# A stream of 256 weight slabs in HBM: slab by slab, or partition by partition

## Chip, cores and metric

One Trainium2 chip, all 8 cores. Every core runs the same program on its own inputs. The metric is the device time of the slowest core in microseconds, for one launch. The cores don't talk to each other.

## What is computed

One layer of a two-branch token mixer over 256 latent tokens with 256 context tokens ahead of them, D_MODEL 2048, all in fp32. Cut to what matters here:

```
shift, scale, gate = split(silu(c) @ w_ada + b_ada, 3)
h_ctx = rms_norm(ctx) * (1 + scale_c) + shift_c
h_x   = rms_norm(x)   * (1 + scale)   + shift
(a_q, a_i, a_ff, a_fb, a_g, b_q, b_k, b_v, b_rf, b_rb, b_g, m_a, m_b) = split(h @ w_in)
o_a = bidirectional gated scan of 16 heads of 128, raster order, from the context's last state
o_b = bidirectional gated scan of 4 heads of 256 x 512, column order, from the context's last state
y = sigmoid(m_a) * (gated_norm(o_a) @ w_pa) + sigmoid(m_b) * (gated_norm(o_b) @ w_pb)
x = x + gate * (y @ w_out)
return rms_norm(x, final_norm_g)
```

The weights (w_ada, w_in, w_pa, w_pb, w_out) are what is large: every core reads nearly all of them once, 256 MB.

## The kernel before

Each core owns 32 of the 256 latent tokens and computes their output rows. What it needs of the other tokens (keys, decays) it computes itself, so it reads all key and gate weights, and the layout of the work is the same on every core.

**The stream.** All weights are packed on the host in the order in which they are used, as one tensor `weights` of 256 slabs. A slab is 128 partitions x 2048 fp32 numbers, 8 KB a partition, 1 MB in all. Two kinds of slab alternate by a list `STREAM` that is worked out ahead. "M" slabs are the moving operand of matmuls for the core's own 32 tokens (L722, L709 and L700; the helper `group_unit`). "K" slabs (40) hold two half slabs of key or gate weights; ScalarE rounds each half to fp32r (`w_hi`, L1055), VectorE takes the rest (`w_lo`, L1304), and TensorE multiplies both with the hidden states of all 512 tokens in three passes (L907 to L909, and L924 to L926).

**The slots.** SyncE alone issues the stream. For each slab n the table `PLACES`, also worked out ahead, gives a slot in SBUF and what must have been used before the slot may be filled again. There are 7 slots (`RING`) from the start; later on other regions serve as slots too, when what lay in them is no longer needed: 8 in `raw_late`, and some in `a_state` and `b_state`. SyncE goes through the slabs strictly in order: wait until the slot is free (L591 for an M slab, L593 for a K slab, L595 to L603 for the others), then issue one DMA of the whole slab (L606), which adds 16 to the slot's semaphore when it has landed. Ahead of the stream SyncE issues the four DMAs of the tokens (1 MB each, L585), behind it the two of the output.

```
sp.dma_start(raw[slot][:, :], w_d[n]).then_inc(raw_here[slot], 16)
```

GpSimd issues the small transfers (constants, masks, rows of gains) on a queue of its own. The readers wait in `arrived` (L521) for the count of their slot.

**The order of the work.** First the modulation (32 M slabs, 128x256 matmuls), in four quarters, between which the B branch's keys start. From about 180 us on, 40 steps: each takes one K slab and two to five M slabs with it, and VectorE, ScalarE and GpSimd do the scans' decays and scores beside them. Then a last part in which the A branch's weighted sums alternate with M slabs (L747, L757 and L700), and at the end the slabs of `pa` and `out`, which have nothing beside them. `STREAM`, `PLACES` and all waits go by the slab's number alone, and nothing in them depends on where a slab lies in memory.

Of the kernel before, what the change touches and what calls it, by code (L numbers as in the profile page):

```python
# [18 lines left out]
P = 128  # L19
# [31 lines left out]
UNIT = 2048  # L51
# [71 lines left out]
STREAM, USED_UP = [], []  # L123
# [200 lines left out]
def build_program():  # L324
    nc = bass.Bass("TRN2", target_bir_lowering=False, dynamic_dma_scratch_size=1024)

    def dram(name, shape, dt=F32, kind="ExternalInput"):
        return nc.dram_tensor(name, list(shape), dt, kind=kind).ap()

    w_d = dram("weights", (len(STREAM), P, UNIT))  # L330
    x_d = dram("tokens", (TILES, P, D))
    cc_d = dram("cond_cols", (P, 2 * KT))
    b_col_d = dram("ada_bias_cols", (P, 2 * KT))
# [18 lines left out]
    with ExitStack() as stack:  # L352
        def sb(name, shape, dt=F32, on=stack):
            return on.enter_context(nc.sbuf_tensor(name, list(shape), dt))

        def sem(name):
            return stack.enter_context(nc.semaphore(name))
# [22 lines left out]
        raw = [sb(f"raw{i}", [P, UNIT]) for i in range(RING)] + raw_late  # L380
# [110 lines left out]
        raw_here = [sem(f"raw_here{i}") for i in range(WIDE + 1)]  # L491
# [41 lines left out]
        def bank_filled(eng, key):  # L533
            bank, before = USE[key]
            eng.wait_ge(bank_done[bank], before + 1)
            return ps[bank]
# [45 lines left out]
        @block.sync  # L582
        def _(sp):
            for t in range(TILES):
                sp.dma_start(xs[:, t, :], x_d[t]).then_inc(x_here[t], 16)  # L585
            for n, (slot, _, content) in enumerate(PLACES):
                if content is not None:

                    was, j = content
                    if was == "M":  # L590
                        sp.wait_ge(m_used, j + 1)  # L591
                    elif was == "K":
                        sp.wait_ge(lo_done, 2 * j + 2)  # L593
                    elif was == "V":
                        bank_filled(sp, ("lev", j))  # L595
                    elif was == "G":
                        bank_filled(sp, ("gM", j))
                    elif was == "S":
                        sp.wait_ge(sc_done if j else sc_ready, 1)
                        if j:  # L600
                            sp.wait_ge(sc_low_done, TILES - 1)
                    elif was == "L":
                        sp.wait_ge(tail_sum, j + 1)  # L603
                    else:
                        bank_filled(sp, ("gaT", j))
                sp.dma_start(raw[slot][:, :], w_d[n]).then_inc(raw_here[slot], 16)  # L606
            for half in range(2):
                sp.wait_ge(out_ready, half + 1)
                at = slice(half * (CH // 2), (half + 1) * (CH // 2))
                sp.dma_start(out_d[:, at], m_tmp[:, at]).then_inc(out_saved, 16)  # L610
            sp.wait_ge(out_saved, 32)
# [1221 lines left out]
def program():  # L1833
    if "nc" not in _PROGRAM:
        _PROGRAM["nc"] = build_program()
    return _PROGRAM["nc"]
# [125 lines left out]
```

## Time and profile before

| | |
|---|---|
| Median of 3 runs | 896.29 us (894.16 to 898.68) |
| Profiled execution, its own time | 888.85 us |
| Its span, first to last instruction, slowest core | 887.3 us (cores 867.8 to 887.3) |
| PE busy | 804.4 us, 91% |
| DVE, ACT, POOL busy | 423.3, 258.0, 58.2 us |
| DMA moved | 277.45 MB, 313 GB/s on average |

PE is TensorE, DVE is VectorE, ACT is ScalarE, POOL is GpSimd, SP is SyncE. The DMA share is the mean busy share of the core's 16 DMA engines. "PEclk" is the granted TensorE clock as a share of 2.4 GHz. A wait is told from the side of the waiting engine, with what released it.

### The profile page before, as it was taken

How to read it: one execution, taken by the hardware profiler on the slowest of the kernel's cores; microseconds unless marked ns; L12 is line 12 of the kernel's file. 1: busy time of each engine (PE TensorE's matmuls, PEld its weight loads, DVE VectorE, ACT ScalarE, POOL GpSimd, SP SyncE). 2: the span in 40 equal slices, each digit the busy share in tenths (PEclk: the TensorE clock that was granted, in tenths of full speed). 3: DMA queues.
4: the chain of work that ended last, by engine and by line, in shares of the span. 5: the costliest groups of instructions: out<-in, count | busy, mean ns of one | idle time of the engine just before them, and what ended most of it. 6: DMA issues, size and time to landing. Idle time of an engine off the chain costs nothing.

```text
span 887.3 us, 15770 instructions; the slowest of 8 cores (867.8 to 887.3 us)
## 1 busy us (share of the span) xinstructions
PE 804.4 (91%) x5709; PEld 558.2 (63%) x5709; DVE 423.3 (48%) x972; ACT 258.0 (29%) x420; POOL 58.2 (7%) x64
## 2 busy tenths in 40 slices
PE   0769999888899999999999999999999978999784
PEld 0437666544576777768777777777778745777220
DVE  1233453446758678776544435434466555222001
ACT  4534232276766112121223222221233211110100
POOL 3000010022212000000000000000000044000000
PEclk9979999989988888889999999999999987888775
DMA  8999999899977797889999999998999999999995
GB/s 260 344 345 340 330 331 335 290 333 341 342 266 242 245 303 258 256 272 300 342 345 340 293 311 327 346 344 294 326 335 347 309 301 338 347 340 330 332 345 183
DMA packets 39211, 277.45 MB, mean 313 GB/s; under 512 B 4752, under 2 KB 5088, under 8 KB 5856
## 3 DMA queue, kind: packets, MB, share of 16 engines
q1 hardware_dynamic: 37728, 272.91, 91.8%
q0 software_dynamic: 1264, 3.53, 1.2%
q8 instruction: 47, 0.77, 0.4%
q14 instruction: 28, 0.23, 0.1%
q10 hardware_dynamic: 144, 0.02, 0.0%
HBM read 276.17 MB, written 0.26 MB: 312 GB/s over the span
## 4 chain that ended last, share of the span: by engine, by line
PE 78%; DMA 8%; DVE 5%; ACT 3%; issue 2%; DVEq 2%; ACTq 1%; POOL 0%; SPq 0%; POOLq 0%
PE bank L722 14%; PE bank L924 12%; PE bank L925 12%; PE bank L926 12%; DMA raw_late<-weights 4%; PE bank L907 3%; PE bank L709 3%; PE bank L908 3%; PE bank L909 3%; DMA xs<-tokens 2%; PE bank L757 2%; PE bank L700 2%; DMA raw<-weights 2%; PE bank L747 2%; PE bank L742 2%
## 5 line engine op out<-in xcount | busy, mean ns | idle before, releaser
L924 PE MATMUL bank<-h_hi,w_hi 128*128 128x512 f32 (+1 forms) x512 | 195.1, 381 | 0.0
L925 PE MATMUL bank<-h_lo,w_hi 128*128 128x512 f32 (+1 forms) x512 | 191.9, 375 | 0.0
L926 PE MATMUL bank<-h_hi,w_lo 128*128 128x512 f32 (+1 forms) x512 | 191.9, 375 | 0.0
L1055 ACT ACTIVATE w_hi<-raw 128x1024 fp32r<-128x1024 f32 x78 | 82.3, 1057 | 274.1 <-PE bank L926 195.9
L1304 DVE TENSOR_TENSOR w_lo<-raw,w_hi 128x1024 fp32r<-128x1024 f32 x78 | 94.8, 1223 | 130.8 <-ACT w_hi L1055 130.4
L924 PEld LDWEIGHTS bank<-h_hi,w_hi 128*128 128x128 f32 x512 | 101.9, 199 | 13.7 <-issue 3.8
L926 PEld LDWEIGHTS bank<-h_hi,w_lo 128*128 128x128 f32 x512 | 101.3, 198 | 10.6
L925 PEld LDWEIGHTS bank<-h_lo,w_hi 128*128 128x128 f32 x512 | 101.4, 198 | 9.9
L722 PE MATMUL bank<-raw,h_own 128*32 128x512 f32 x576 | 71.9, 620 | 0.5 <-DMA raw<-weights 0.5
L709 PE MATMUL bank<-raw,small 128*32 128x256 f32 x512 | 35.2, 413 | 32.2 <-DMA raw<-weights 32.2
L907 PE MATMUL bank<-h_hi,w_hi 128*128 128x512 f32 x128 | 54.3, 424 | 0.0
L908 PE MATMUL bank<-h_lo,w_hi 128*128 128x512 f32 x128 | 52.0, 406 | 0.0
L909 PE MATMUL bank<-h_hi,w_lo 128*128 128x512 f32 x128 | 51.5, 402 | 0.0
L709 PEld LDWEIGHTS bank<-raw,small 128*32 128x32 f32 x512 | 15.7, 115 | 47.5 <-issue 40.7
L722 PEld LDWEIGHTS bank<-raw,h_own 128*32 128x32 f32 x576 | 16.4, 111 | 38.3 <-issue 38.3
L722 PE MATMUL bank<-raw,e_state 128*32 128x512 f32 x192 | 30.7, 738 | 4.9 <-DMA raw<-weights 4.9
L907 PEld LDWEIGHTS bank<-h_hi,w_hi 128*128 128x128 f32 x128 | 25.3, 198 | 13.2 <-issue 8.2
L669 POOL DMA_DIRECT2D e_state<-rows x4 | 2.2, 541 | 443.1 <-DVEq L1710 177.3
L1272 ACT ACTIVATE w_hi<-bank 128x512 fp32r<-128x512 f32 x16 | 9.6, 597 | 69.9 <-PE bank L757 69.9
L909 PEld LDWEIGHTS bank<-h_hi,w_lo 128*128 128x128 f32 x128 | 25.3, 198 | 5.8
L908 PEld LDWEIGHTS bank<-h_lo,w_hi 128*128 128x128 f32 x128 | 25.3, 198 | 4.7
L647 POOL TENSOR_TENSOR a_state<-a_state,b_state 128x512 f32<-128x512 f32 x16 | 21.2, 1346 | 101.2 <-ACT b_state L1174 101.2
(268 smaller groups left out, 1038.1 us busy)
## 6 DMA issues: line engine op xcount, KB each, us to landing
raw<-weights SPq DMA_DIRECT2D x211, 1024.0 KB, 13.6
b_state<-weights SPq DMA_DIRECT2D x24, 1024.0 KB, 15.3
raw_late<-weights SPq DMA_DIRECT2D x17, 1024.0 KB, 22.5
xs<-tokens SPq DMA_DIRECT2D x4, 1024.0 KB, 13.8
a_state<-weights SPq DMA_DIRECT2D x4, 1024.0 KB, 20.1
e_state<-rows POOLq DMA_DIRECT2D x5, 256.0 KB, 8.1
e_state<-level_masks_b POOLq DMA_DIRECT2D x1, 448.0 KB, 7.4
b_state<-decay_weights POOLq DMA_DIRECT2D x6, 64.0 KB, 10.6
```

The costliest lines, as they stand in the source:

```text
L647: pool.tensor_tensor(fB[n % 2], fB[n % 2], zab[n % 2], ALU.add).then_inc(lf_ready, 1)
L700: mm = pe.matmul(bank[j * OWN:(j + 1) * OWN, i * P:(i + 1) * P], g_a[kt % SUMS][:, head * OWN:(head + 1) * OWN], w[:, head * P:(head + 1) ...
L709: mm = pe.matmul(bank[j * OWN:(j + 1) * OWN, 0:B_DK], lhs, w[:, at + j * B_DK:at + (j + 1) * B_DK], start=k == 0, stop=k == KT - 1)
L722: mm = pe.matmul(bank[j * OWN:(j + 1) * OWN, :], lhs, w[:, j * CH:(j + 1) * CH], start=kt == 0, stop=kt == KT - 1)
L907: pe.matmul(dst, hi, h_hi[:, kt, :], start=i == 0, stop=False)
L908: pe.matmul(dst, hi, h_lo[:, kt, :], start=False, stop=False)
L909: mm = pe.matmul(dst, lo, h_hi[:, kt, :], start=False, stop=i == KQ - 1)
L924: pe.matmul(dst, hi, h_hi[:, kt, first_slot:SLOTS], start=kt == 0, stop=False)
L925: pe.matmul(dst, hi, h_lo[:, kt, first_slot:SLOTS], start=False, stop=False)
L926: mm = pe.matmul(dst, lo, h_hi[:, kt, first_slot:SLOTS], start=False, stop=kt == KT - 1)
L1055: act.activation(w_hi[half][:, :], w[:, half * (UNIT // 2):(half + 1) * (UNIT // 2)], ACT.Copy).then_inc(hi_done, 1)
L1304: dve.tensor_tensor(w_lo[half][:, :], raw[slot][:, half * (UNIT // 2):(half + 1) * (UNIT // 2)], w_hi[half][:, :].bitcast(F32), ALU.subtra ...
```

## The change

The tensor `weights` goes from (slab, partition, 2048) to (partition, slab, 2048). On the host it is transposed; on the chip SyncE reads slab n as 128 rows of 8 KB, one from each partition's block of 256 x 8 KB = 2 MB. Before, the same 128 rows lay side by side in one piece of 1 MB. The slab's place in SBUF, the order and the waits are as they were.

```diff
-    w_d = dram("weights", (len(STREAM), P, UNIT))
+    w_d = dram("weights", (P, len(STREAM), UNIT))
...
-                sp.dma_start(raw[slot][:, :], w_d[n]).then_inc(raw_here[slot], 16)
+                sp.dma_start(raw[slot][:, :], w_d[:, n]).then_inc(raw_here[slot], 16)
...
-            "weights": stream,
+            "weights": np.ascontiguousarray(stream.transpose(1, 0, 2)),
```

## Rows read from the trace of the kernel before

**Rows 1.** The cores: span and mean granted TensorE clock.

```profile
core 0: 887.3 us, clock 0.904
...
core 5: 867.8 us, clock 0.955
```

**Rows 2.** The page, core 0: busy time of the engines; DMA in 40 equal slices.

```profile
PE 804.4 (91%) x5709; PEld 558.2 (63%) x5709; DVE 423.3 (48%) x972; ACT 258.0 (29%) x420; POOL 58.2 (7%) x64
...
DMA  8999999899977797889999999998999999999995
GB/s 260 344 345 340 330 331 335 290 333 341 342 266 242 245 303 258 256 272 300 342 345 340 293 311 327 346 344 294 326 335 347 309 301 338 347 340 330 332 345 183
```

**Rows 3.** DMA queues: packets, MB, share of 16 engines over the span.

```profile
q1 hardware_dynamic: 37728, 272.91, 91.8%
q0 software_dynamic: 1264, 3.53, 1.2%
q8 instruction: 47, 0.77, 0.4%
q14 instruction: 28, 0.23, 0.1%
```

**Rows 4.** Core 0 by stretch: length, then each engine's busy time, PEclk, DMA share, GB/s.

```profile
0.00:25.00 25.00, 0.15 (x4) 0.18 (x8) 2.28 (x11) 11.38 (x14) 7.69 (x16) 1.00 0.87 276
25.00:58.00 33.00, 22.46 (x230) 12.64 (x230) 11.75 (x24) 16.24 (x29) 0.00 (x0) 0.87 1.00 339
58.00:180.00 122.00, 114.82 (x864) 78.31 (x854) 50.10 (x101) 36.99 (x58) 5.28 (x9) 0.98 0.97 327
180.00:300.00 120.00, 109.60 (x660) 72.74 (x660) 81.71 (x252) 77.37 (x142) 22.24 (x18) 0.86 0.91 306
300.00:440.00 140.00, 140.00 (x902) 103.83 (x901) 96.42 (x188) 28.93 (x40) 1.07 (x2) 0.86 0.86 277
440.00:560.00 120.00, 118.75 (x789) 89.06 (x791) 54.28 (x127) 29.42 (x44) 0.54 (x1) 1.00 0.97 325
560.00:720.00 160.00, 160.00 (x1118) 120.57 (x1114) 83.11 (x189) 39.70 (x56) 7.24 (x7) 1.00 0.97 330
720.00:820.00 100.00, 92.32 (x837) 67.43 (x828) 38.23 (x72) 12.69 (x23) 13.63 (x11) 0.80 0.98 330
```

**Rows 5.** Waits of SyncE: us in total, times, longest.

```profile
SPq L591 <- PE bank L722: 477.7, 129, 16.3
SPq L591 <- PE bank L709: 130.6, 39, 15.2
SPq L591 <- PE bank L700: 59.9, 15, 4.6
```

**Rows 6.** Waits of TensorE for slabs: us in total, times, longest.

```profile
PE bank L709 <- DMA raw<-weights: 32.2, 5, 24.9
...
PE bank L722 <- DMA raw<-weights: 5.4, 4, 1.8
```

**Rows 7.** The chain that ended last, at its last slab: start us, us, what.

```profile
846.47 31.69 DMA raw_late<-weights
```

**Rows 8.** The stream's issues by tile (duration ns min/median/max), and their landing.

```profile
raw<-weights SPq DMA_DIRECT2D x211, 1024.0 KB, 13.6
...
L606 SPq DMA_DIRECT2D raw<-weights x211: 327/328/3433, 3.8 to 842.3; - x106
...
DMA to landing us min/median/max: 6.3/14.0/35.4
```

**Rows 9.** Rates of 1 us slices, 600 to 640 us.

```profile
GB/s 311 352 303 360 336 336 401 385 238 320 434 336 16 0 90 344 344 344 352 295 246 311 180 295 303 328 319 328 320 360 311 369 295 311 352 270 393 279 418 369
```

**Rows 10.** Core 0 by short stretches near the end, columns as in rows 4.

```profile
840.00:845.00 5.00, 5.00 (x44) 1.40 (x38) 0.00 (x0) 0.00 (x0) 0.00 (x0) 0.81 1.00 339
870.00:875.00 5.00, 3.55 (x16) 0.46 (x16) 0.00 (x0) 0.00 (x0) 0.00 (x0) 0.50 0.99 359
```

## The prediction

> **What bounds the kernel now.** I read the cores first: they end between 867.8 and 887.3 us, at granted TensorE clocks of 0.904 to 0.955 [rows 1], so no core stands apart and what follows is read on the slowest, core 0. The page's head comes next: PE is busy 804.4 us, 91% of the span [rows 2], which alone looks like a kernel bound by TensorE. The DMA line beside it says otherwise: in 30 of 40 slices the engines are busy nine tenths or more, and the best slices all stop at 340 to 347 GB/s [rows 2]. By queue, the one that carries the weights takes 91.8% of 16 engines' span, and all four together 91.8 + 1.2 + 0.4 + 0.1 = 93.5% [rows 3]. So two resources are close to their bound at once, and the kernel changes hands between them.
>
> Which one holds in which stretch is told by the windows [rows 4]: from 25 to 180 us and from 440 to 820 us the DMA share is 0.97 to 1.00; only from 180 to 440 us does it fall to 0.91 and 0.86, where PE is busy 110 of 120 and 140 of 140 us. The waits tell the same from both ends. SyncE waits for TensorE to free a slot 477.7 + 130.6 + 59.9 = 668.2 us [rows 5]; that is not a stall of the transfers, because the ring holds 7 slabs and a slab lands 13.6 us after its issue (median), which is 4.3 slabs of 3.13 us (below), so the queue still has work while SyncE waits. TensorE waits for slabs only 32.2 + 5.4 = 37.6 us (and a few tenths more), 24.9 of it for the very first one [rows 6]. Summed, the DMA engines have 6.5% of 887.3 us, 57.7 us, without work. About 13 of that lie at the ends: 3.2 us in the first 25 us (share 0.87) and 9.5 us after the last slab, which the last chain piece on it puts at 846.47 + 31.69 = 878.2 us [rows 4, 7]. The other 45 us are pauses in which all slots are full. That is all the slack there is against a slower stream.
>
> **The change part by part.** It alters one thing, where the rows lie. The order of the slabs, the slots, the semaphores and every instruction stay. Each slab still goes to 128 partitions of 8 KB.
>
> 1. *Packets, issue, bytes.* 37728 packets on the weight queue are 260 slabs (256 of weights, 4 of tokens) x 144, plus 2 output transfers x 144; 144 is 128 rows and 16 small ones. So a slab is already moved as 128 packets of one row each, though its rows lie side by side [rows 3, 8]. Splitting the slab in memory therefore takes away no longer packet, and I cost this at nothing. An issue takes SyncE 327 to 328 ns, against 3.1 us of transfer [rows 8]; were it twice as long it would hide under SyncE's own 668 us of waiting. If that cover went, 256 x 0.33 = 84 us would lie on the queue, but only if SyncE were the bound.
>
> 2. *The price of a row.* Before, the 128 rows of a slab fill 1 MB without a gap. After, row p starts p x 256 x 8 KB = p x 2 MB further on, so all 128 rows have the same address but for the bits from 2 MB up, and the next slab lies only 8 KB beside it. No row of the trace shows such a transfer. The engine time per byte now is 0.918 x 16 x 887.3 us / 272.91 MB = 47.8 us per MB, or, over the span, 814.5 us for 260 slabs, 3.13 us each. The weights' part is 814.5 x 256/260 = 802.0 us. Call f the factor on it.
>
> From below: f = 1, the memory does not care. Below nothing is not excluded: single slices of 1 us reach 434 GB/s, and in the 40 us around them others stay near 340 [rows 9], so something other than the engines sets the usual rate, and another placement could ease it.
>
> From above: a slab that lands quickest needs 6.3 us from its issue [rows 8]. If rows that collide made the slabs follow one another without overlap, each would cost that: f = 6.3/3.13 = 2.0.
>
> Between these, the nearest rows of reads from places that are not next to each other are the two instruction queues: 47 packets, 0.77 MB, 0.4% is 56.8/0.77 = 73.7 us per MB, f = 1.54 (1.35 to 1.74 for the rounding of 0.4); 28 packets, 0.23 MB, 0.1% is 14.2/0.23 = 61.7 us per MB, f = 1.29, with 0.1 rounded so coarsely that it says little [rows 3]. They read scattered pieces of 16 and 8 KB while the stream runs beside them. They differ from this change in their targets, so this is a loose analogy. I take 1.545, the firmer of the two and near the middle of the bounds.
>
> 3. *What becomes of the waits.* A slab would then take 802.0 x 1.545/256 = 4.84 us. TensorE's mean work on a slab is 804.4/256 = 3.14 us, so the stream is late everywhere. The pauses of the DMA engines go (45 us of slack are used up at f = 1 + 45/802 = 1.056), SyncE's waits for slots go, and TensorE, ACT and DVE wait for slabs instead; everything they do hides under the transfers but the ends.
>
> The sum: 802.0 x 1.545 = 1239.1 us, plus tokens and output 12.5, plus the three other queues 1.7% x 887.3 = 15.1, plus the ends 12.7, is 1279.4 us of span. The profiled execution took 888.85 us for a span of 887.3, so 1.55 us lie around it: 1281 us. That is against 888.85; the median of the three runs is 896.29, 0.8% above. Part of that gap is TensorE's clock, behind which a stream of this length would not stand, so I add nothing for it.
>
> *A rule weighed against this.* The trace's own full rate is about 345 GB/s, and f = 1.545 means 272.91/1.279 ms, about 213 GB/s on average. The Trainium skill (DMA: Bandwidth & Descriptors, Latency and other measured facts) reports copies between memory tensors of 128 rows of 16 KiB: 207 GB/s per direction at a row pitch of 512 KiB, 164 at 2 MiB, 103 at 4 MiB, and 214 once the pitch is padded by 4 KiB. Applied as an absolute rate, an estimate from that page is 272.91 MB/164 = 1664 us and the same small terms, about 1705 us; as a proportion, 214/164 = 1.30, it would be 802 x 1.30 + 41.9, about 1086 us. No run here shows either yet, and its copies also write with that pitch, which these loads do not.
>
> **The rivals.**
>
> *A: the rows collide fully.* Rows equal in all lower address bits are served one after another, and slabs do not overlap. Price 256 x 6.3 + 12.5 + 15.1 + 12.7 + 1.6 = 1655 us. For it: the sustained rate stops at about 345 GB/s [rows 2] though single slices reach 434 [rows 9], so something outside the engines already limits it, and it has nothing to spare. Against it: several slabs are in flight, 8 KB apart, and the engines can drift apart. The page of the Trainium skill named above states a loss of this size.
>
> *B: the memory does not care (not slower).* Rows stay 8 KB in one piece, packets are the same in number and size, and an 8 KB row may be long enough to pay for the jump. Then nothing moves: 896 us. It decides as long as f stays below about 1.005; above that the stretches whose DMA share is 0.97 to 1.00 pass the loss on, and above 1.056 all of it. For it: rows 3 and 8, which show the row as the unit already, at the full rate.
>
> *C: mild loss.* f = 1.29, the other instruction queue: 802.0 x 1.29 + 41.9 = 1076 us.
>
> *D: TensorE slows itself.* While it waits for slabs at the end (870 to 875 us) its granted clock is 0.50, the lower level of 1.2 GHz, with 3.55 of 5 us busy; at 840 to 845 us, always busy, it is 0.81 [rows 10]. If every wait did this throughout, TensorE's work would be 804.4 x 0.904/0.50 = 1454 us and it would be the bound again: with its first wait and the end, about 1490 us. Against it: a TensorE that is always busy is granted more again, as at 840 us, and the ring lets it catch up. I think the stream stays the bound.
>
> *E: faster.* The new placement spreads the reads better. What can be won is TensorE's waits other than the first, 37.6 - 24.9 = 12.7 us [rows 6]: 896.3 - 12.7, about 884 us, as the tokens ahead of the first slab are not touched.
>
> **How the numbers follow.** Within 0.5% is about what a measurement of this kernel can tell from no change. Chances: forecast (f from 1.39 to 1.72, 1157 to 1420 us) 0.33; between A and the forecast, D among it (1420 to 1700) 0.17; beyond that 0.07; C (901 to 1157) 0.17; B 0.20; E 0.06. Slower is 0.33 + 0.17 + 0.07 + 0.17 = 0.74, same 0.20, faster 0.06. The forecast's own range is 1157 to 1420 us. The whole range begins at B's lower edge, 891 us, because B is too likely to leave out, and ends at A with the DMA's pauses of 45 us kept, 1655 + 45 = 1700 us. It leaves out 0.13.
>
> **What would show it.** Right: the same packets and megabytes, the DMA share 0.97 or more in every stretch at a flat rate near 215 GB/s, slabs landing some 1.5 times as late, SyncE's waits for TensorE mostly gone and waits for weights on TensorE, ACT and DVE of hundreds of us, PE busy a little longer than 804 us through a lower clock. Tokens at the start and the small transfers as quick as now. Wrong: a rate still at 340 GB/s (B); all 16 engines busy at 165 to 175 GB/s (A); a rate well under the engines' with idle DMA between, and PE always busy at 0.5 (D); more packets than 37728, which would mean that the row is cut differently, and that my point 1 failed.

## The result, and the profile after

The changed kernel takes 2034.8 us (median of 4 runs, 2028.4 to 2038.9) beside 895.6 us (4 runs, 894.2 to 898.7) of the kernel before: a ratio of 2.269, 95% interval 2.261 to 2.278. The cores end between 2019.8 and 2037.1 us, so no core stands apart. In some executions, whatever the kernel, the cores of one die take some per cent longer at a lower granted clock; three of e1's ten runs below (948 to 954 us) were such, and the ratios given with an interval leave them out. Below is the page of the slowest, core 7: first the busy times, then granted clock, DMA share and rate in 40 slices, then the queues.

```profile
PE 1016.7 (50%) x5709; PEld 644.4 (32%) x5709; DVE 420.1 (21%) x972; ACT 255.7 (13%) x420; POOL 57.2 (3%) x64
...
PEclk9666776666677677677676767767767768755555
DMA  9979999999999999989999999999999999999997
GB/s 174 135 136 124 132 139 137 135 126 133 136 137 148 127 136 138 135 143 137 136 138 132 136 133 131 133 138 136 138 130 136 139 141 139 134 140 142 142 140 105
DMA packets 39211, 277.45 MB, mean 136 GB/s; under 512 B 4752, under 2 KB 5088, under 8 KB 5856
...
q1 hardware_dynamic: 37728, 272.91, 97.4%
```

Against [rows 2, 3]: the same 37728 packets and 272.91 MB, but the rate is flat at 124 to 148 GB/s from the second slice to the last but one, where it was 242 to 347. The DMA share looks as healthy as before, even healthier. With the same packets and bytes, a share that rises while the rate falls says that an engine also counts as busy while its packet waits, so share and rate have to be read together: the engine time per MB went from 47.8 to 0.974 x 16 x 2037.1/272.91 = 116.3 us. The stream's part is 0.974 x 2037.1 - 12.5 (tokens and output, priced as before) = 1971.6 us, 7.70 us a slab against 3.13: f = 1971.6/802.0 = 2.46.

Who waits now, on TensorE and on SyncE (us in total, times, longest):

```profile
PE bank L722 <- DMA raw<-weights: 357.4, 77, 7.6
PE bank L709 <- DMA raw<-weights: 220.3, 34, 34.1
PE bank L924 <- DVE w_lo L1304: 189.6, 25, 9.1
```

```profile
SPq L591 <- PE bank L722: 840.1, 122, 18.5
SPq L591 <- PE bank L709: 370.2, 40, 24.3
SPq L593 <- DVE w_lo L1304: 308.3, 31, 17.8
```

The last of these before, which stood beside [rows 5]:

```profile
SPq L593 <- DVE w_lo L1304: 31.7, 12, 11.7
```

TensorE waits hundreds of us for M slabs, and for the halves of K slabs behind ACT and DVE, where it had 37.6 us of such waits for M slabs [rows 6] and none for `w_lo` at L924. SyncE's waits for slots did not go, they doubled: 1518.6 us against 668.2 [rows 5] + 31.7. A ring of 7 slots that is always full of outstanding transfers makes its issuer wait for the reader too: the next slot comes free only when the slab in it, which is the one that arrived last, has been used. Such a wait doesn't tell who is the bound; the wait of the reader does. The landing does as well, here the stream's DMAs from issue to landing:

```profile
DMA to landing us min/median/max: 30.1/57.6/96.6
```

Seven slabs of 7.7 us are 54 us: what a slab mostly waits for is the six ahead of it. The median was 14.0 us before [rows 8].

### The profile page after: what moved, and what is told of

The parts are those of the page before. It is cut to its first block, busy times and chain, and to the rows that moved or that the text cites. A ratio compares the mean times of both kernels' runs of the same rounds, so it can differ in the third digit from the quotient of the medians.

```text
span 2037.1 us, 15770 instructions; the slowest of 8 cores (2019.8 to 2037.1 us)
## 1 busy us (share of the span) xinstructions
PE 1016.7 (50%) x5709; PEld 644.4 (32%) x5709; DVE 420.1 (21%) x972; ACT 255.7 (13%) x420; POOL 57.2 (3%) x64
## 2 busy tenths in 40 slices
DMA packets 39211, 277.45 MB, mean 136 GB/s; under 512 B 4752, under 2 KB 5088, under 8 KB 5856
## 3 DMA queue, kind: packets, MB, share of 16 engines
q1 hardware_dynamic: 37728, 272.91, 97.4%
## 4 chain that ended last, share of the span: by engine, by line
another core or an unknown queue 45%; DMA 28%; PE 20%; ACTq 2%; ACT 2%; issue 2%; DVE 1%; DVEq 0%; SPq 0%
DMA raw<-weights 28%; PE bank L722 5%; PE bank L709 2%; ACTq L1132 2%; PE bank L924 1%; PE bank L925 1%; PE bank L926 1%; PE bank L700 1%; PE bank L757 1%; PE bank L907 1%; PE bank L742 1%; PE bank L766 1%; PE bank L743 1%; PE bank L908 1%
## 5 line engine op out<-in xcount | busy, mean ns | idle before, releaser
L924 PE MATMUL bank<-h_hi,w_hi 128*128 128x512 f32 (+1 forms) x512 | 213.2, 416 | 189.6 <-DVE w_lo L1304 189.6
L925 PE MATMUL bank<-h_lo,w_hi 128*128 128x512 f32 (+1 forms) x512 | 207.1, 404 | 0.0
L722 PE MATMUL bank<-raw,h_own 128*32 128x512 f32 x576 | 104.8, 817 | 204.0 <-DMA raw<-weights 203.9
L924 PEld LDWEIGHTS bank<-h_hi,w_hi 128*128 128x128 f32 x512 | 112.6, 220 | 210.4 <-issue 198.4
L709 PE MATMUL bank<-raw,small 128*32 128x256 f32 x512 | 55.7, 576 | 185.8 <-DMA raw<-weights 185.8
L926 PEld LDWEIGHTS bank<-h_hi,w_lo 128*128 128x128 f32 x512 | 111.2, 217 | 13.0
L722 PE MATMUL bank<-raw_late,e_state 128*32 128x512 f32 x104 | 25.2, 1057 | 64.5 <-DMA raw_late<-weights 64.5
L757 PE MATMUL bank<-ident_s,b_state 128*128 128x128 f32 x64 | 17.4, 427 | 38.7 <-ACT b_state L1226 38.7
L722 PE MATMUL bank<-raw,cols 128*32 128x512 f32 x128 | 21.8, 764 | 29.8 <-DMA raw<-weights 29.8
L907 PEld LDWEIGHTS bank<-h_hi,w_hi 128*128 128x128 f32 x128 | 29.0, 227 | 17.7 <-issue 11.7
L722 PE MATMUL bank<-b_state,e_state 128*32 128x512 f32 x72 | 15.7, 955 | 36.9 <-DMA b_state<-weights 36.9
## 6 DMA issues: line engine op xcount, KB each, us to landing
e_state<-rows POOLq DMA_DIRECT2D x5, 256.0 KB, 16.3
```

The source lines that it names most:

```text
L709: mm = pe.matmul(bank[j * OWN:(j + 1) * OWN, 0:B_DK], lhs, w[:, at + j * B_DK:at + (j + 1) * B_DK], start=k == 0, stop=k == KT - 1)
L722: mm = pe.matmul(bank[j * OWN:(j + 1) * OWN, :], lhs, w[:, j * CH:(j + 1) * CH], start=kt == 0, stop=kt == KT - 1)
L757: mm = pe.transpose(bank[:, t * P:(t + 1) * P], h_sum[:, t * P:(t + 1) * P], ident[:, :])
L907: pe.matmul(dst, hi, h_hi[:, kt, :], start=i == 0, stop=False)
L924: pe.matmul(dst, hi, h_hi[:, kt, first_slot:SLOTS], start=kt == 0, stop=False)
L925: pe.matmul(dst, hi, h_lo[:, kt, first_slot:SLOTS], start=False, stop=False)
```

## The experiments

Times are medians. e1 has ten runs, e8 five, e11 four, e12 three, the others two, which is enough for the large effects but doesn't tell one or two per cent apart. In e4, e5, e6, e9 and e10 fewer cores are launched, so the tokens of the others aren't computed.

**e1: 8 KB more in each partition's block.**

```diff
-    w_d = dram("weights", (P, len(STREAM), UNIT))
+    w_d = dram("weights", (P, len(STREAM) * UNIT + 2048))
...
+                sp.dma_start(raw[slot][:, :], w_d[:, n * UNIT:(n + 1) * UNIT]).then_inc(raw_here[slot], 16)
```

> Partition-first as in the change, but each partition's block is 2 MB + 8 KB long. Theory A (rows whose addresses agree in all the lower bits are served by the same part of the memory and wait for each other): the rows no longer agree, the time returns to that of before, 890 to 905 us, at 330 to 345 GB/s. Theory B (a slab that is not one piece of 1 MB costs more, whatever the distance): nothing returns, 2000 to 2070 us at 136 GB/s.

Measured: 885.7 us beside 880.9, ratio 1.002 (0.997 to 1.007). The rows of a slab are still over 2 MB apart in 128 single pieces, spread over the same 256 MB, and the whole loss is gone. The page's DMA lines, core 0:

```profile
DMA  9999999999988898999999999999999999999995
GB/s 263 339 337 335 336 321 334 317 330 337 338 274 226 263 298 262 268 325 321 332 340 333 317 308 323 335 339 316 328 328 340 323 305 333 337 337 327 334 337 190
```

The reader is to see the rate of [rows 2] again. Theory B, that 128 separate rows cost more than one piece, falls. What costs is the exact distance of 2 MB, at which the addresses of all rows agree in the lower part, that is in every bit below 2 MB.

**e2, e7, e16: other distances of the rows.** The stream is cut into blocks of 64, 128 and 32 slabs, each partition-first, so that rows lie 512 KB, 1 MB and 256 KB apart. Of e2:

```diff
+    w_d = dram("weights", (len(STREAM) // 64, P, 64, UNIT))
...
+                sp.dma_start(raw[slot][:, :], w_d[n // 64, :, n % 64]).then_inc(raw_here[slot], 16)
```

> Four blocks of 64 slabs, each partition-first: rows of a slab are 512 KB apart in place of 2 MB. Theory A: rows then differ in two more address bits (512 KB and 1 MB); if these bits choose the place in the memory the loss is smaller, f (time of a slab against before) 1.0 to 1.6, 900 to 1330 us; if they don't, it is as at 2 MB, 2035 us. Theory B: as at 2 MB, 2000 to 2070 us.

> Two blocks of 128 slabs, rows 1 MB apart. Between 512 KB (983 us) and 2 MB (2035 us): if each address bit that the rows do not share halves what collides, about 1200 to 1500 us (at 512 KB two other bits vary than at 2 MB and the loss was 11% of the time). If bit 20 has no part in it, 2035 us; if it is the one that counts, about 983 us.

> Eight blocks of 32 slabs, rows 256 KB apart. If more varying bits help further: at most 2% above before (512 KB gave 983 us), 880 to 915 us. If what is left at 512 KB is the price of 128 single rows whatever their distance: 960 to 1000 us, though e1 with its 8 KB offset spoke against it.

**e8, e12: smaller offsets on top of 2 MB**, 4 KB (1024 numbers) and 1 KB (256 numbers) in place of e1's 2048 numbers.

> Block of 2 MB + 4 KB a partition. Theory A with the place chosen by address bits of 4 KB and up: as with 8 KB more, 875 to 895 us beside a kernel before of 881 us. If only bits of 8 KB and up choose: every second row pair agrees and the time lies clearly higher, over 950 us.

> Block of 2 MB + 1 KB a partition. Rows 8 partitions apart then differ by 8 KB, neighbours by 1 KB. Theory A by bits of 8 KB and up (e1 full, e4k not full): slower than with 4 KB (976), between 1000 and 1600 us. If any offset that makes rows of different engines start 8 KB apart does: 880 to 985 us. If neighbours have to differ: near 2035 us.

Measured, the five with the change and e1:

```
distance of rows      time     before beside it   ratio
256 KB              883.2 us     888.1            0.994
512 KB              982.9        880.9            1.116
1 MB               1179.3        893.8            1.319
2 MB               2034.8        895.6            2.272
2 MB + 1 KB        1210.3        896.3            1.350
2 MB + 4 KB         976.2        893.8            1.092
2 MB + 8 KB         885.7        880.9            1.005
```

The ratios are of the medians. With an interval on record they are 1.098 (1.064 to 1.132) for 4 KB and 1.337 (1.297 to 1.378) for 1 MB. Each doubling of the distance from 256 KB costs more than the one ahead of it, though at 256 KB itself nothing is lost that two runs (876.3 and 890.1 us) can show. Each larger offset gives more back: 1 KB already returns 72% of the loss ((2034.8 - 1210.3)/(2034.8 - 895.6)). Both ways lead to rows that agree in fewer low address bits. Agreement alone isn't the price: at 256 KB all bits below 256 KB still agree, and that is free. e2 and e16 met their first expectations, e7 came in just under its range, e12 in its first, e8 at its second reading (over 950 us): an offset of half a row still leaves some 10%.

The rates of e7 by stretch (columns as in [rows 4]) show that the stages of the kernel have nothing to do with it:

```profile
25.00:180.00 155.00, 107.03 (x740) 68.52 (x742) 43.42 (x80) 42.46 (x67) 4.68 (x8) 0.86 1.00 224
180.00:440.00 260.00, 214.76 (x1271) 139.16 (x1264) 125.16 (x346) 95.91 (x173) 21.86 (x19) 0.79 0.99 237
440.00:820.00 380.00, 317.53 (x1863) 237.82 (x1862) 154.47 (x342) 64.47 (x94) 1.61 (x3) 0.85 0.97 238
820.00:1100.00 280.00, 219.49 (x1694) 146.75 (x1693) 90.78 (x188) 38.74 (x68) 21.43 (x18) 0.82 0.95 241
```

**e3 and e11: which rows collide.** Here e3 keeps 8 neighbouring partitions of a slab side by side and puts the 16 such groups 16 MB apart. e11 keeps the 16 groups 8 KB apart and puts row 0, 1, ... 7 of the groups in 8 blocks, 32 MB apart.

```diff
+    w_d = dram("weights", (16, len(STREAM), 8, UNIT))
...
+                sp.dma_start(raw[slot][:, :], w_d[:, n]).then_inc(raw_here[slot], 16)
```

and of e11

```diff
+    w_d = dram("weights", (8, len(STREAM), 16, UNIT))
...
+                sp.dma_start(raw[slot][:, :], w_d[:, n].rearrange("r g u -> g r u")).then_inc(raw_here[slot], 16)
```

> Memory holds 16 blocks of 16 MB; in each, 8 neighbouring partitions of every slab lie side by side (64 KB). Theory A with engines colliding that work on different groups of 8 partitions at the same time: still slow, over 1500 us. Theory A with the rows that one engine reads in sequence colliding: fast, under 950 us. Theory B: 16 pieces in place of 128, so about an eighth of the loss, 895 + 1140/8, about 1040 us.

> The complement of e3: 8 blocks of 32 MB; row 0 of each group of 8 partitions in the first, row 1 in the second, and so on, so that the 16 groups of 8 partitions lie 8 KB apart. If the colliding rows are those that the 16 engines read at the same time, one from each group: fast, 880 to 950 us. If it is rows read one after another by one engine: slow, over 1500 us. Both slow: it is the far distance itself within one slab (and e1 would have to be explained anew).

Measured: e3 1602.7 us beside 880.9, e11 1139.3 us beside 896.3. With rows of different groups agreeing, 63% of the loss of the change is there; with rows within a group agreeing, 21%. e3 met its first reading (over 1500 us). e11 met neither of its ranges, 880 to 950 us and over 1500 us, and its third reading, that far distance in itself costs, is what e1 rules out. So it stays open whether it matters which engine reads a row. Both expectations take each engine to read one group of 8 neighbouring partitions, which no run here shows, and the two runs also differ in how many rows agree (16 against 8) and in their distance (16 against 32 MB). e3 also speeds up along the stream, more than any other run. Core 0, GB/s in 40 slices:

```profile
GB/s 189 141 145 146 144 138 142 152 154 150 139 152 158 158 177 155 178 179 179 176 189 183 182 191 177 190 186 183 198 195 205 197 210 214 212 212 233 225 223 169
```

Why is open.

**e4 and e10: one core alone**, the changed kernel and the kernel before.

```diff
-    res = run_bass_kernel_spmd(program(), in_maps, core_ids=list(range(CORES)))
+    res = run_bass_kernel_spmd(program(), in_maps[:1], core_ids=[0])
```

> The changed kernel, launched on core 0 alone (its output stands in for all parts). Theory A with both cores of a memory in each other's way: faster than 2035 us, down to about half of the loss, 1100 to 1500 us, at 190 to 250 GB/s. If the limit is within one core's own 16 streams: 2035 us as with eight, at 136 GB/s.

> The kernel before on core 0 alone, as the other half of e4. Theory C: a slab side by side finds the memory's whole rate, so the lone core is bound by its engines or by PE, 830 to 880 us, and e4's 1071 us is 1.22 to 1.29 times that: the collision costs a lone core too. If e4 was slower only for being launched alone, this one is slower than 900 as well.

Measured: 1071.2 us (1056.1 and 1086.3) and 844.2 us (841.7 and 846.6). A lone core keeps 27% of loss (25 to 29% by the single runs) in place of 127%, a little less than e4's expectation of 1100 to 1500 us; e10 met its own. Its stream, e4's in the first fence, runs near 260 GB/s; e10's in the second reaches 422, with engines that have time to spare:

```profile
GB/s 293 249 237 250 256 261 268 243 259 256 265 268 291 232 259 258 261 255 257 259 260 269 256 253 231 266 258 257 266 265 246 259 264 264 266 261 248 266 271 130
DMA packets 39211, 277.45 MB, mean 256 GB/s; under 512 B 4752, under 2 KB 5088, under 8 KB 5856
```

```profile
DMA  8998798798766587779978768887879697999895
GB/s 307 422 413 304 284 379 323 290 419 352 286 259 267 206 317 305 307 305 364 391 307 342 310 252 356 347 325 323 326 296 382 266 380 321 421 418 410 314 383 231
```

With a mean of 256 GB/s a lone core moves almost what two move together, 2 x 136 = 272. Side by side, two move 2 x 345 = 690 in their full slices, and a lone core up to 422 in one slice. So the collision costs a lone core rate as well; it costs little time because the kernel before, alone, needs only 277.45 MB/840.2 us = 330 GB/s.

**e5, e6 and e9: which cores share.** The same edit with core_ids [0, 1], [0, 2] and [0, 1, 2].

> The changed kernel on cores 0 and 1 only. Theory C (the rows that agree have one fixed capacity, some 265 to 272 GB/s, in the memory that two neighbouring cores share): as with eight cores, 136 GB/s each, 1950 to 2050 us. If the loss from 1071 to 2035 us came of all eight cores together (power, fabric), two cores are near the lone one, 1050 to 1300 us.

> The changed kernel on cores 0 and 2 only. Theory C: they do not share a memory, so each has its 256 to 265 GB/s, 1050 to 1100 us, as the lone core. The rival (any two cores): as e5.

> The changed kernel on three cores. Theory C (a capacity shared by two neighbours) with the cores placed one after another: two of them span about 2022 us and the third, whose neighbour is idle, about 1085 us. If e6 showed that any two cores hinder each other: all three alike, over 2022 us, up to 3000.

Measured: e5 2029.7 us, e6 2027.2 us, e9 2018.8 us. e5 met its first expectation and says that two cores are enough for the whole loss: the other six add nothing. e6 missed. The list [0, 2] promised cores with a core between them, and both were as slow as in e5. e9 explains it, by its cores:

```profile
core 0: 2011.1 us, clock 0.691
core 1: 2012.7 us, clock 0.683
core 2: 1011.8 us, clock 0.892
```

Two of three at 2011 and 2013 us and the third at 1012 us, in one launch of one program: capacity is shared by two, and the third had no partner. The third core's own line:

```profile
DMA packets 39211, 277.45 MB, mean 274 GB/s; under 512 B 4752, under 2 KB 5088, under 8 KB 5856
```

Its 274 GB/s beside e4's 256 say that the capacity is known only roughly. The likely reason for e6 is that a launch puts its n programs on the first n cores whatever numbers are asked for; that was inferred, not looked at. The Trainium skill (HBM Reference, opening and Specifications (TRN2)) says that the memory is shared between pairs of NeuronCores. e9 agrees, with its 2011, 2013 and 1012 us.

**e13 and e14: one slab in flight**, the changed kernel and the kernel before.

```diff
+                if n:
+                    sp.wait_ge(raw_here[PLACES[n - 1][0]], 16 * (PLACES[n - 1][1] + 1))
```

> The changed kernel, but SyncE waits for each slab to land before it issues the next: one slab in flight. If the collision lies among the 128 rows of one slab: a slab takes its 7.7 us and the latency that was hidden (about 3 us more), 256 x 10.7 + 40, about 2780 us. If it lies between slabs in flight, whose rows are 8 KB apart: one alone is nearly as quick as in e14, both about 1600 to 1750 us.

> The kernel before with one slab in flight. By the quickest landing of before (6.3 us, the price of the prediction's rival A): 256 x 6.3 + 40, about 1650 us. If that quickest landing still had another slab's transfer beside it, less: 256 x 5.2 + 40, about 1370 us.

Measured: 2292.0 us and 1350.4 us. From issue to landing, e13 first:

```profile
DMA to landing us min/median/max: 7.4/8.8/26.2
```

```profile
DMA to landing us min/median/max: 4.7/4.9/21.1
```

A slab with nothing of its own core beside it takes 8.8 us in the change and 4.9 before. By the spans (40.3 us off for tokens, small queues and ends) it is (2291.0 - 40.3)/256 = 8.79 and (1346.7 - 40.3)/256 = 5.10: 3.69 us more, 81% of the 4.57 us that a slab costs more with seven in flight. So the collision lies mainly among the 128 rows of one slab and those that the neighbour core reads at the time; all 8 cores ran here, so the two aren't told apart. That is e13's first reading, but its size, 2780 us, was guessed too high: one slab in flight added 8.79 - 7.70 = 1.09 us in place of the 3 us of its sum, and why isn't shown. e14 fits its second reading.

**e15: every second slab side by side.**

```diff
+                sp.dma_start(raw[slot][:, :], v_d[n // 2] if n % 2 == 0 else w_d[:, n]).then_inc(raw_here[slot], 16)
```

> Even slabs side by side as before, odd slabs with rows 2 MB apart. If the cost is each strided slab's own: half of the loss, 3.13 and 7.7 us in turn, 128 x 10.8 + 40, about 1430 us. If the strided ones also slow those beside them, or are themselves helped by the others' filling the idle part of the memory, it lies off that: over 1600 or under 1250 us.

Measured: 1282.7 us beside 888.1, between the two readings (1430 us, and under 1250). Two slabs take (1283.4 - 40.3)/128 = 9.71 us in place of 3.13 + 7.70 = 10.83. The cost is mostly each strided slab's own, but not quite additive: with half of the slabs strided, 394.6/1139.2 = 35% of the loss is there, not 50%.

## Why the prediction was wrong

The sign was right, with 0.74 on it, and the time lies far outside the range (1700 us at most).

- **What bounds the kernel: right.** The weight queue was the resource with no slack; a slower stream went straight into the time.
- **Point 1, packets, issue, bytes: right.** 37728 packets before and after. The issue of a slab into `raw` kept its median of 328 ns. Late in the stream, where up to 15 and more slots are open, issues did take long (median 6.5 us into `raw_late`, 7.3 us into `a_state`), and with one slab in flight (e13) these issues have a median of 328 ns again. So they are held back by the transfers outstanding, and as the DMA share stays at 0.97 no cost of their own is seen. e1 shows that the split into 128 places costs nothing.
- **Point 2, the price of a row: this is the step that failed.** It took f = 1.545 from the instruction queue; f is 2.46. That term was 802.0 x 1.545 = 1239.1 us and measured 1971.6: 732 of the 758 us by which the profiled span of 2037.1 exceeds the forecast one of 1279.4. (Most of the rest is time in which the DMA engines have no work: the queues' shares add up to 98.2%, which leaves 36.7 us where the sum had 12.7.) The analogy was empty: it took what instruction reads cost as the cost of scattered reads, and e1 shows that 128 separate rows cost nothing more than one piece. What costs is that the addresses agree, and no row of before had such a read. The 128 rows at 2 MB are the opposite of scattered.
- **The upper bound, f = 2.0: wrong twice.** It supposed that collisions could at worst undo the overlap of slabs, at 6.3 us each. But a slab alone takes 4.9 us when its rows are side by side (e14), so 6.3 was no such floor; and rows collide within a slab, which takes 8.8 us alone (e13). A duration taken from uncollided transfers can bound the loss of overlap, not the loss of parallel service within one transfer. That wanted a bound of another kind: 16 DMA engines served strictly one by one would make f = 16, and nothing in the trace excluded a part of that.
- **Rival A had the mechanism** (rows equal in the lower address bits are served one after another) with a price of 1655 us, through that bound. What it left out is the neighbour core: the lone core takes 1071 us (e4), and only two on one memory take 2035. Seen afterwards, a capacity between e4's 256 GB/s and the pair's 272, about 265, divided by two, gives 272.91/133, about 2050 us. A hint of this was in the profile: single slices of 434 GB/s beside a usual 345 [rows 9] spoke for a limit outside the core's own engines. The prediction noted it and did not follow what it means for a loss. That full collision would also end all overlap of slabs was not so: 7.70 us a slab with seven in flight is less than the 8.79 of one at a time (e13).
- **The rule of the Trainium skill** (DMA: Bandwidth & Descriptors, Latency and other measured facts) pointed the right way: row pitches at large powers of two are slow, padding helps. As an absolute rate its 164 GB/s gave about 1705 us, the nearest of all the prices that the prediction named (about 1693, as the 272.91 MB have the tokens in them and the small terms add their 12.5 us again). The loss that the page states at 2 MiB, 214 against 164 or 1.30, is not of rival A's size; only the absolute rate is. In detail the trace differs, and the measurement decides: here 512 KB costs 11.6% (the page's copies lose 3%, 207 against 214), and 4 KB of padding leaves 9% (its copies are whole again); of the offsets tried only 8 KB, one row of this stream, gives all back. And at 2 MB a core here got 136 GB/s with its neighbour at work and 256 alone, and neither is 164.
- **Rivals B and C** fell with the result; **E** too. e16 (883 beside 888) and e1 show that another placement of full rate brings nothing either.
- **Rival D, the clock:** right as a side effect. TensorE's granted clock fell where it waits for slabs: in the last stretch below (columns as in [rows 4]) it is 0.50, the level of 1.2 GHz, with TensorE busy 37 of 137 us. Its busy time grew from 804.4 to 1016.7 us. But TensorE is idle half of the span, so nothing hangs on it.

```profile
700.00:1000.00 300.00, 161.59 (x840) 111.70 (x837) 89.78 (x178) 26.46 (x38) 1.07 (x2) 0.71 0.97 138
...
1900.00:2037.00 137.00, 37.08 (x154) 5.37 (x150) 3.65 (x6) 1.78 (x5) 0.00 (x0) 0.50 0.90 128
```

- **What would show it:** a flat rate, a DMA share of 0.97 or more in nearly all of the span and the reader's waits came as written, but the rate is 136 GB/s and not near 215, and slabs land 57.6/14.0 = 4.1 times as late, not 1.5. The token loads kept their time (14.0 us to landing, 13.8 before), while GpSimd's small ones did not: `rows` took 16.3 us to land in place of 8.1. "SyncE's waits for TensorE mostly gone" was wrong, as said with the result, and "a little longer than 804 us" was too little.
- **A slip without effect:** after the last slab there are 887.3 - 878.2 = 9.1 us of span, not 9.5.

What stays open: which address bits choose the place that collides, and what that place in the memory is. The runs show that rows which agree in all bits below 512 KB, 1 MB or 2 MB are costly, the last most, that at 256 KB nothing is lost, that an offset of 8 KB takes the loss away, and that two cores share the capacity. Why e3 becomes faster along its stream is open too, and a distance of 4 MB was not tried.

## What to carry to other kernels

Look at the distance between the rows of one transfer before anything else: a partition-first layout whose block is a large power of two (here 256 KB added nothing to the time, 512 KB 12%, 1 MB 32%, 2 MB 127%) can more than halve the rate, with every instruction and packet as before, and here one row more of padding per partition restored it. Test such a layout with the neighbour core at work, as a lone core hid most of it here (27% in place of 127%). And where no row of the trace shows a behaviour, do not let the nearest row set the upper end: ask what kind of service could be lost, and leave the range open that far.

## What was not expected of the hardware

- Two neighbouring cores share one capacity for colliding rows: 136 GB/s each together, means of 256 and 274 GB/s for one without its neighbour, and 2011, 2013 and 1012 us for three cores in one launch.
- An offset of 1 KB between neighbouring rows, an eighth of a row, already returns 72% of the loss.
- Colliding slabs were cheaper between slabs that don't collide: 35% of the loss for 50% of the slabs.
- A lone core gets up to 422 GB/s of a side-by-side stream, with eight cores at work 347 at most in any of the 40 slices of core 0; the kernel before is 844 us alone and 896 in company.
